# Output norm ahead of ScalarE's block copies in a gated delta rule kernel

## The edit

In ScalarE's program the squares of the last chunk and the roots of the group before, which stood behind the four block copies, stand ahead of them. The wait for A_T and the copies are themselves unchanged, and so are all other engines' programs. In group 0 there is no group before, and its order is the same.

```diff
                     ins.then_inc(decay_ready, 1)
+                if g:
+                    out_squares(g - 1, v_of[(g + 1) % 2], (NT - 1,))
+                    out_roots(g - 1)
                 for b in rows_of_scalar:
                     r = slice(BLK * b, BLK * b + BLK)
                     act.wait_ge(a_ready, HG * (g + 1))
                     act.dma_start(block_view(blocks_d, b), diagonal[0][r, :, r]).then_inc(blocks_moved, 16)
-                if g:
-                    out_squares(g - 1, v_of[(g + 1) % 2], (NT - 1,))
-                    out_roots(g - 1)
                 for j in range(2):
                     act.wait_ge(kr_done, 2 * g + j + 1)
```

## What the kernel has to compute

```python
a_mat = jnp.where(strict, jnp.einsum('bhnid,bhnjd->bhnij', kb, k) * decay, 0.0)
ia = a_mat + jnp.eye(c, dtype=a_mat.dtype)
u = lax.linalg.triangular_solve(ia, vb, left_side=True, lower=True, unit_diagonal=True)
w = lax.linalg.triangular_solve(ia, kb * jnp.exp(g)[..., None], left_side=True, lower=True,
                                unit_diagonal=True)
...
_, o = lax.scan(step, s0, xs)
...
gate = jax.nn.silu(z.reshape(bsz, t, GDN_V_HEADS, GDN_HEAD_V).astype(jnp.float32))
o = rms_norm(o, norm_w) * gate
```

## Where the time went without the edit

| what | value |
|---|---|
| time, median of 3 | 1835.22 us (1834.66 to 1835.53) |
| profiled execution: its time, its span | 1834.66 us, 1832.8 us |
| TensorE matmul busy | 1792.1 us, 98% of the span |
| VectorE busy | 1005.8 us, 55% |
| ScalarE busy | 719.1 us, 39% |
| mean granted TensorE clock | 0.994 of full speed |
| chain that ended last, by engine | PE 86%, DVE 6%, ACT 4%, DMA 2% |

### Profiler output for the unedited kernel

One profiled execution on the slowest core, in us unless ns is written; L12 is line 12 of the kernel. 1 busy time (PEld: TensorE's weight loads), 2 busy tenths in 40 slices (PEclk: granted clock), 3 DMA queues, 4 the chain that ended last, 5 costly groups with the idle time before them and its releaser, 6 DMA issues.

```text
span 1832.8 us, 26619 instructions
## 1 busy us (share of the span) xinstructions
PE 1792.1 (98%) x10587; PEld 1445.5 (79%) x10587; DVE 1005.8 (55%) x1750; ACT 719.1 (39%) x1357; POOL 115.7 (6%) x48
## 2 busy tenths in 40 slices
PE   8999999999999999999999999889999999999998
PEld 6778888888887888888887876458876778888887
DVE  4635657466537444554543656643423587777434
ACT  5644555465444212112233524654223432223323
POOL 1123131222002000000001000000000100000000
PEclk9999999999999999999999999999999999999999
DMA  6422222222225322233222450032312222233221
GB/s 190 83 60 70 60 70 57 73 70 61 92 92 134 106 93 92 92 101 105 92 92 82 95 120 24 1 91 93 116 52 91 89 92 92 92 104 102 92 75 63
DMA packets 183184, 158.18 MB, mean 86 GB/s; under 512 B 36977, under 2 KB 179886, under 8 KB 183050
## 3 DMA queue, kind: packets, MB, share of 16 engines
q1 hardware_dynamic: 172672, 152.88, 27.2%
q0 software_dynamic: 1248, 3.19, 1.2%
q10 hardware_dynamic: 9163, 0.72, 0.4%
HBM read 152.77 MB, written 3.73 MB: 85 GB/s over the span
## 4 chain that ended last, share of the span: by engine, by line
PE 86%; DVE 6%; ACT 4%; DMA 2%; issue 1%; ACTq 0%; SPq 0%; DVEq 0%
PE bank L735 14%; PE bank L736 14%; PE bank L737 14%; PE bank L836 5%; PE bank L838 5%; PE bank L837 5%; PE bank L725 4%; PE bank L935 3%; PE bank L937 3%; PE bank L936 3%; PE bank L1058 1%; PE bank L1069 1%; PE bank L1321 1%; PE bank L1080 1%; PE bank L998 1%
## 5 line engine op out<-in xcount | busy, mean ns | idle before, releaser
L1500 ACT ACTIVATE w_hi<-ring 128x2048 fp32r<-128x2048 f32 x122 | 233.9, 1917 | 544.0 <-PE bank L737 390.8
L735 PE MATMUL bank<-h_hi,w_hi 128*128 128x512 f32 x1056 | 413.8, 392 | 2.2 <-DVE w_lo L2107 2.0
L737 PE MATMUL bank<-h_hi,w_lo 128*128 128x512 f32 x1056 | 411.5, 390 | 0.0
L736 PE MATMUL bank<-h_lo,w_hi 128*128 128x512 f32 x1056 | 411.5, 390 | 0.0
L2107 DVE TENSOR_TENSOR w_lo<-ring,w_hi 128x2048 fp32r<-128x2048 f32 x101 | 231.2, 2289 | 252.7 <-ACT w_hi L1500 252.7
L735 PEld LDWEIGHTS bank<-h_hi,w_hi 128*128 128x128 f32 x1056 | 198.6, 188 | 47.6 <-issue 4.6
L737 PEld LDWEIGHTS bank<-h_hi,w_lo 128*128 128x128 f32 x1056 | 198.6, 188 | 41.4
L736 PEld LDWEIGHTS bank<-h_lo,w_hi 128*128 128x128 f32 x1056 | 198.7, 188 | 41.2 <-issue 0.5
L836 PE MATMUL bank<-h_hi,w_hi 128*128 128x512 f32 x432 | 170.5, 395 | 1.7 <-DVE arena L2787 1.0
L2827 POOL TENSOR_TENSOR w_lo<-ring,w_hi 128x2048 fp32r<-128x2048 f32 x20 | 91.8, 4591 | 1257.8 <-ACT w_hi L1500 1134.2
L838 PE MATMUL bank<-h_hi,w_lo 128*128 128x512 f32 x432 | 168.2, 389 | 0.0
(11 more groups left out here) (432 smaller groups left out, 2444.0 us busy)
## 6 DMA issues: line engine op xcount, KB each, us to landing
ring<-in_sc_w_in SPq DMA_DIRECT2D x32, 1024.0 KB, 5.4
ring<-in_gdn_w_in SPq DMA_DIRECT2D x24, 1024.0 KB, 5.4
ring<-in_w_up SPq DMA_DIRECT2D x22, 1024.0 KB, 5.1
ring<-in_gdn_w_out SPq DMA_DIRECT2D x8, 1024.0 KB, 5.1
ring<-in_sc_w_out SPq DMA_DIRECT2D x8, 1024.0 KB, 5.2
ring<-in_w_down SPq DMA_DIRECT2D x8, 1024.0 KB, 5.2
ring<-in_w_in SPq DMA_DIRECT2D x4, 1024.0 KB, 5.5
ring<-in_w_mk SPq DMA_DIRECT2D x4, 1024.0 KB, 5.2
```

Source lines behind the costliest of these rows:

```text
L735: pe.matmul(o, a_hi(k), b_hi(k), start=(k == tiles[0]), stop=False)
L736: pe.matmul(o, a_hi(k), b_lo(k), start=False, stop=False)
L737: mm = pe.matmul(o, a_lo(k), b_hi(k), start=False, stop=(k == tiles[-1]))
L1500: act.activation(w_hi[:, plan[n]["pair"], :], ring[:, n % 2, :], ACT.Copy).then_inc(w_hi_ready, 1)
```

## Timing with the edit

New time over old: 1.0052, so slower.

| | before | with the change |
|---|---|---|
| median | 1834.94 us (1832.44 to 1835.53, 4 runs) | 1845.27 us (1843.71 to 1846.20, 4 runs) |
| ratio to before | | 1.0052, 95% interval 1.0035 to 1.0070 |
| profiled execution: time, span | 1834.66 us, 1832.8 us | 1843.78 us, 1842.0 us |
| TensorE matmul busy | 1792.1 us | 1795.4 us |

The kernel is slower by 10.3 us by the medians. The stretch of group 3 in the timeline after answers to the earlier trace rows; the columns are start, duration, engine and line, with the idle time before in brackets. The changed block copies are now line L1739.

What follows compares the result with a forecast made beforehand. The bound was taken to be a hand-over between engines in each group of heads, block copies to readback to inversion to TensorE; 3 x 2.1 = 6.3 us, a little given back: 1835.2 + 6.1 = 1841.3 us, range 1838.9 to 1843.4 us.

Steps and rivals of the forecast that it cites:

- The moved wait: ScalarE's copies issue after the roots, the readback 3.3 us later, VectorE's inversion 2.1 us late in three groups: 6.3 us.
- The gain of the earlier squares: Squares run during VectorE's products, so the means come 0.8 us earlier and the scaling before the inversion ends 0.7 us earlier.
- What follows moves along: Behind the inversion no slack stands, as TensorE already waits at its end; later work is released by it and shifts equally.
- short waits that would disappear: A little given back from the 6.3 us of three late inversions, leaving 6.1 us on top of 1835.2 us.

## Afterwards

### Why the prediction had the direction right and the size wrong

**The main cause.** The change makes the kernel slower, 1834.9 to 1845.3 us, because the norm's roots stand ahead of ScalarE's four block copies. The roots wait for means that VectorE forms only behind its own products, so the copies issue 3.0 us later in a group of heads (8.01 instead of 4.99 us after the group's first decay), SyncE's readback of the blocks is late, VectorE's inversion waits for it, and TensorE's levels, which build the full inverse, wait for the inversion. With the roots put back behind the copies, and the squares left ahead, the kernel took 1833.4 us, a ratio of 0.9998 (0.9987 to 1.0008) to before. And with the order untouched but three products put ahead of the inversion, which delayed it by 2.27 us in each of three groups, it took 1846.4 us. A late inversion is enough for the whole loss. At equal granted clock both kernels lie some 7.5 us above the kernel before (a fit over 67 executions); the rest of the loss goes with a lower clock.

**The moved wait: right, with some luck in its size.** The prediction read that the copies would issue after the roots, the readback 3.3 us later than before, and the inversion 2.1 us late in each of three groups, 6.3 us. In the trace the readback issues 2.8 us later and the inversion starts 2.28, 1.80 and 2.79 us late, 6.87 us. The issue came sooner than forecast by half a microsecond, but the readbacks of groups 1 and 3 landed after 2.7 and 3.2 us, where every one before took 1.9 to 2.0 us. The two misses nearly cancel, 1.4 us too much for the issues and 1.8 us too little for the landings. The late landings have a match in the traces: issued 2.8 us later, the readback runs into a packet of 16 KB on the queue called "q8 instruction", and it lands 1.2 us after that packet's end. It is so in all nine readbacks of eight traces that took 2.4 us or more, and none of the other 23 has such a packet in its first 1.5 us.

**The gain of the earlier squares: right, and hidden.** The prediction gave 0.8 us of earlier means per group. They come 0.81 us earlier after the group's first decay, and it buys nothing as long as the readback lands last. With the roots behind the copies the inversion did start 0.8 us earlier in each group; the traces gain 1.7 us over three groups, and the times don't separate it from nothing.

**"What follows moves along": the step that failed.** The prediction took one microsecond of late inversion for one microsecond of time and gave back 0.2 us for short waits that would disappear. It came to +6.1 us, 1841.3 us, with 1843.4 us as the upper bound, against 1845.3 us measured. Two terms behind the inversion had no price in it:

- TensorE's clock. Behind the start of the levels the two profiles of the change lose 2.4 and 2.5 us, of which some 1.6 to 2.0 us are the clock. Before, TensorE idled 1.0 to 1.2 us ahead of the levels of groups 1 to 3 and the levels ran at a granted clock of 1.00. With the change it idled 2.3 to 3.9 us, and in groups 2 and 3 the first 10 us of the levels had a mean clock of 0.83, a third of the time at 1.2 GHz. With nine unread matmuls in that idle time the clock stayed at 1.00 in all groups in both profiles, the loss behind the start of the levels fell to 0.5 and 0.8 us, and on one chip, with six executions of each, the median fell from 1845.2 to 1842.7 us. The intervals of their ratios to the kernel before overlap (1.0044 to 1.0074 and 1.0031 to 1.0061), but five of the six executions with these matmuls are faster than all six of the change, and the mean clock of all executions on record is 0.9949 before, 0.9929 with the change and 0.9947 with the matmuls added. The Trainium skill, in "TensorE: Matmul & The Clock Gate", section "HAM oscillation — how this bites in real kernels", describes such a case: a wait for a DMA between two bursts of matmuls lets the clock drop to half, and the next burst starts slow. The trace agrees in groups 2 and 3, and in group 1 the clock stayed at 1.00 after 2.50 us of idle.
- The way back of the inverses. The levels start 8.06 us late in sum where the inversion is 6.87 us late; nearly all of the 1.2 us between falls in group 2, where the inverses take 6.42 instead of 5.26 us from their store to TensorE. It was so in group 2 of all five profiles whose inversion was delayed by 1.8 us or more there, and not where it was delayed by 0.7 us. There too a 16 KB packet of "q8 instruction" starts 1.0 to 1.5 us after the issue of the last copy, which lands 1.2 us after its end. No run moves the packet alone. The Trainium skill, in "DMA: Bandwidth & Descriptors", section "Latency and other measured facts", has the access time of HBM grow with load. No run here varied that load, and the late transfers told here go with the one packet.

Together, 6.87 + 1.19 + 2.41 = 10.47 us in groups 1 to 3, against 6.1 us forecast. So the direction, the wait and its place came as foretold, and the price behind it was short by 3.6 us. The median moved by 10.3 us; the stretches behind the groups differ by up to 2 us between the two traces, with the clock there, and that is not the work of the change.

**What stays open.** The idle time ahead of the levels does not by itself say whether the clock falls. In the two profiles of the change it stayed full after 2.50 and 2.74 us in group 1 and fell after 2.25 and 2.39 us in group 3, and with only the inversion late it fell after 2.56 us in group 1 and stayed full after 2.37 us in group 3. Adding TensorE's short waits while it turns the outputs doesn't sort them either: 3.8 and 4.3 us in all with full clock, 4.0 and 3.8 us with the lower one. Open is also what sets the moment of the 16 KB packet: with the matmuls in the idle time it came 0.5 us behind the readback's issue of group 3 in one profile and 3.8 us ahead of it in the other.

### What to carry to other kernels

Ahead of a DMA issue that others wait for, put no instruction that waits for a third engine: the squares were harmless there, the roots, with a wait for VectorE of 2.4 us, cost ten in this kernel. When a forecast lengthens an idle time of TensorE ahead of a burst, price the clock as well: 10 us at a mean clock of 0.83 are up to 1.7 us lost, and the idle time before the change (1.0 to 1.2 us, full clock) says nothing of one twice as long. Where the idle time can't be removed, a few unread matmuls that end before the data lands kept the clock. And when a short transfer that others wait for moves in time, look in the trace at which other packets it will fly beside: here two of three readbacks and one of the ways back met one, 0.7 to 1.2 us each.

### What the runs showed of the hardware that was not expected

- After 2.3 to 4.0 us of idle TensorE ran the next 3 us at as little as 0.50 of its clock, in some groups and not in others; nine matmuls of 0.22 us in the gap kept it at 1.00 in all six gaps of two profiles.
- The same 128 KB readback landed 1.9 to 2.0 us after its issue in the four groups before, and after 2.7, 1.9 and 3.2 us in groups 1 to 3 when it issued 2.8 to 2.9 us later in the group. The late ones fly beside a single 16 KB packet of the instruction queue and land 1.22 or 1.23 us after its end, in nine cases of nine.
- A delay of 2.27 us, added three times to a chain of hand-overs, cost 12.4 us by the medians (1834.0 to 1846.4 us), not 6.8; at equal mean clock it is some 7.5 us by the fit.
